# Projections of a hybrid decoder trunk: the order of the products over the two token halves

## The chip, the cores and the metric

The kernel runs on one core of one Trainium2 chip. The metric is the device time of one execution in microseconds, lower is better. Engines are PE (TensorE, the matrix engine; PEld is its weight load), DVE (VectorE), ACT (ScalarE), POOL (GpSimd) and SP (SyncE, which here only issues DMAs).

## The reference, cut to what matters

One step of a decoder trunk of two layers, for a prompt of 512 tokens and 8 samples of 8 tokens that share the weights (576 tokens). Each layer norms its input, projects it to 5648 columns, runs three branches on them (a state space branch with a convolution, a retention branch, a pooling branch), and projects their 2048 joined outputs back:

```python
h = rmsnorm(x, norm_w)
proj = jnp.einsum('bld,de->ble', h, w_in)
z, xbc, dt_raw, q, k, v, g_ret, u, g_pool = split_cols(proj, IN_SIZES)
...
mix = jnp.concatenate([y_ssd.astype(f32), y_ret.astype(f32), y_pool], axis=-1).astype(x.dtype)
x = x + jnp.einsum('ble,ed->bld', mix, w_out)
```

All is float32. The outputs are the normed x after the last layer and the new states of all branches.

## The kernel before, in words

**Units.** The two projections of a layer are cut into 60 units (`UNITS`), each with a 128 x 1024 block of weights: 44 for the input projection (values, queries, keys, convolution inputs, pooling inputs, gates; the 16 columns of dt are apart) and 16 for the output projection, which goes over 2048 inputs in two groups of 8 units. A unit's inputs are 1024 long, so it has 8 steps k of 128 (`KT`). Its output is 128 columns by 576 tokens, in two halves of 288 tokens (`HALF`), and each half has a PSUM bank of its own: `acc` has two pairs of banks, and a unit takes the pair of its parity (`acc_of`). While one unit is summed, the other pair is read out by ACT or DVE.

**Products.** To keep float32 accuracy in one pass each, weights and inputs are split into a high and a low part, rounded to the fast float32 form. `products(u, half, k)` (L558) issues the three products of one half and one step: high weights by high inputs (L564), high weights by low inputs (L565), low weights by high inputs (L566), all added into the half's bank. Each `pe.matmul` becomes a weight load and a matmul. ACT makes the high weights (L962) and DVE the low ones (L1250) of a unit from what SP has loaded, one unit ahead.

**Order.** PE's program is written out by hand. In the first units (`project_first` for units 0 and 1 of layer 0, interleaved, and `project_again` for unit 0 of layer 1) the order is: for each k, half 0 and then half 1, three products each. In all other units (`project`) it is: half 0 for all 8 steps, then half 1 for all 8 steps, 24 products each. `project_last` takes units 58 and 59 of layer 1 half by half. The last product of a unit raises `proj`; the readers of `acc` and the writers of the next weights wait for that.

**Waits and work in between.** `project` waits at its start for the split weights and for the bank pair to be read. Three kinds of unit also wait at each step for their inputs: the first unit on the normed input (`EARLY`, `h_lo`), the first output unit (`mix_lo`, written by DVE at L1654) and the ninth (`y_lo`). Between the products of some units, other matmuls of the branches are put in (`between` after step `at`, `then` after step `then_at`, counted through both halves from 0 to 15): retention's sample sums at 2 and 9 (`S_RST`), the state space branch's sample sums (`ssd_sums`, L746, read by DVE at L1491) at 7, 2 and 8, `ssd_norm_sum` at 4, two of `ret_norm_sum` (L834) at 12. The state space chunks, their turns and sums (`ssd_turn`, `ssd_y`), and the first two `ret_norm_sum`, stand between units.

Of the kernel before, what the change touches and what calls it, by code (L numbers as in the profile page):

```python
# [20 lines left out]
HALF = TOK // 2  # L21
KT = D_MODEL // P
# [25 lines left out]
EARLY = 5  # L48
# [3 lines left out]
OUT_CHUNKS = D_MODEL // P  # L52
# [78 lines left out]
def trunk(nc: bass.Bass, a):  # L131
    with ExitStack() as ctx:
        top = [(nc.sbuf_base + 63) // 64 * 64]

        def place(name, shape, dt=F32, at=None):
            size = 4
            for d in shape[1:]:
                size *= d
            off = top[0] if at is None else at
            t = nc.alloc_sbuf_tensor_at(name, shape, dt, offset=off)  # L140
            if at is None:
                top[0] = off + (size + 31) // 32 * 32
                assert top[0] <= nc.sbuf_usable_end, (name, top[0] - nc.sbuf_usable_end)
            return t
# [3 lines left out]
        def sem(name, per_layer=0):  # L148
            s = ctx.enter_context(nc.semaphore(name))
            each[s.num] = per_layer  # L150
            return s

        def counted(now):

            def of(signal, n, layer=None):
                return signal, n + each[signal.num] * (now() if layer is None else layer)

            return of
# [3 lines left out]
        w_hi = place("w_hi", [P, 2, KT, P], F32R)  # L162
        w_lo = place("w_lo", [P, 2, KT, P], F32R)
# [86 lines left out]
        def acc_of(unit):  # L250

            return acc[:, unit % 2, :, 0:HALF]

        def halves(ap):
            return ap.rearrange("p (a n) -> p a n", a=2)

        def cols(t):
            return slice(t * CH, t * CH + (CH if t < TILES - 1 else SMP))
# [8 lines left out]
        def strip(i):  # L267
            return slice(32 * i, 32 * (i + 1))
# [31 lines left out]
        h_lo = sem("h_split", KT)  # L300
# [58 lines left out]
        mix_lo = sem("mix_split", 8)  # L359
# [10 lines left out]
        y_lo = sem("ssd_out_split", KT)  # L370
# [20 lines left out]
        def whole(l, u):  # L391

            return l * UNITS + u

        def raw_h(part, j):

            return mix[:, j // 4, part, j % 4, :]
# [148 lines left out]
        def _(pe):  # L546
            l = 0
            of = counted(lambda: l)

            def operands(u, k, c):  # L550

                if u < EARLY:
                    return raw_h(0, k)[:, c], raw_h(1, k)[:, c]
                if U_OUT <= u < U_OUT + OUT_CHUNKS:
                    return mix[:, k // 4, 0, k % 4, c], mix[:, k // 4, 1, k % 4, c]
                return hin[:, 0, k, c], hin[:, 1, k, c]

            def products(u, half, k):  # L558

                unit = whole(l, u)  # L560
                out = acc_of(unit)[:, half, :]
                hi, lo = operands(u, k, slice(half * HALF, (half + 1) * HALF))
                wh, wl = w_hi[:, unit % 2, k, :], w_lo[:, unit % 2, k, :]
                pe.matmul(out, wh, hi, start=k == 0, stop=False)  # L564
                pe.matmul(out, wh, lo, start=False, stop=False)  # L565
                return pe.matmul(out, wl, hi, start=False, stop=k == KT - 1)  # L566

            def dt_parts(first, end):

                for half in range(2):  # L570
                    for k in range(first, end):
                        if half == 0 and l:
                            pe.wait_ge(*of(x_new, OUT_CHUNKS + k + 1, l - 1))
                        elif half == 0 and k % 2 == 0:
                            pe.wait_ge(*of(s_x[k // 2], 16))
                        r = strip(k % 4)
                        mm = pe.matmul(mb[r, half, 0:HALF], wdt[:, k, :], halves(x[:, k, :])[:, half, :],
                                       start=k < 4, stop=k >= 4)
                if end == KT:
                    mm.then_inc(dt_sum, 1)  # L580
# [9 lines left out]
            def project_first():  # L590

                pe.wait_ge(*of(dt_w_ok, 1))
                dt_parts(0, 2)
                for step in range(KT + LAG):
                    if step == LAG:
                        dt_parts(2, 4)
                    if step == KT + LAG - 1:
                        norm_sum(0)
                        dt_parts(4, KT)
                    for u, k in ((1, step - LAG), (0, step)):  # L600
                        if not 0 <= k < KT:
                            continue
                        if u == 0:
                            pe.wait_ge(*of(p_lo, k + 1))
                        if u == 0 and k == 0:
                            pe.wait_ge(w0_lo, 1)
                        elif k == (0 if u else KT // 2):
                            pe.wait_ge(*of(w_split, u + 1))
                        for half in range(2):
                            mm = products(u, half, k)  # L610
                        if k == KT - 1:
                            mm.then_inc(proj, 1)

            def project_again():

                pe.wait_ge(*of(dt_w_ok, 1))
                dt_parts(0, KT - 1)
                dt_parts(KT - 1, KT)
                pe.wait_ge(*of(w_split, 1))
                pe.wait_ge(*of(x_new, 2 * OUT_CHUNKS - 1, l - 1))  # L620
                for k in range(KT):
                    if k == KT // 2:
                        norm_sum(l)
                    pe.wait_ge(*of(p_lo, k + 1))
                    for half in range(2):
                        mm = products(0, half, k)
                mm.then_inc(proj, 1)

            def project(u, between=None, at=KT - 1, then=None, then_at=KT):

                pe.wait_ge(*of(w_split, u + 1))
                o = u - U_OUT
                if u == 1:
                    pe.wait_ge(*of(x_new, 2 * OUT_CHUNKS, l - 1))
                elif o < 2:
                    pe.wait_ge(*of(evac, u - 1))
                else:
                    pe.wait_ge(*of(x_new, o - 1))
                for half in range(2):
                    for k in range(KT):  # L640
                        if half == 0 and u == EARLY:
                            pe.wait_ge(*of(h_lo, k + 1))
                        if half == 0 and o == 0:
                            pe.wait_ge(*of(mix_lo, k + 1))
                        if half == 0 and o == OUT_CHUNKS:
                            pe.wait_ge(*of(y_lo, k + 1))
                        mm = products(u, half, k)
                        if half * KT + k == at and between is not None:
                            between()
                        if half * KT + k == then_at and then is not None:  # L650
                            then()
                mm.then_inc(proj, 1)

            def norm_sum(at):

                last = tmp[:, (KT - 1) % 2, :]
                if at:
                    pe.wait_ge(sq_all, at)
                    for half in range(2):
                        mm = pe.matmul(mb[:, 2 + half, 0:HALF], ones, halves(ssq[:, :])[:, half, :],  # L660
                                       start=True, stop=True)
                    mm.then_inc(nsum, 1)
                    return
                pe.wait_ge(*of(sq_add, KT - 1, at))
                for half in range(2):
                    pe.matmul(mb[:, 2 + half, 0:HALF], ones, halves(ssq[:, :])[:, half, :], start=True, stop=False)
                pe.wait_ge(*of(sqd, KT, at))
                for half in range(2):
                    mm = pe.matmul(mb[:, 2 + half, 0:HALF], ones, halves(last)[:, half, :], start=False, stop=True)
                mm.then_inc(nsum, 1)  # L670
# [218 lines left out]
            for l in range(DEPTH):  # L889
                if l == 0:  # L890
                    project_first()
                else:
                    project_again()
                for u in range(1, UNITS if l + 1 < DEPTH else UNITS - 2):
# [37 lines left out]
                    if u == S_STK:  # L932
                        pe.wait_ge(*of(tab_in, 16))
                        pe.wait_ge(*of(stk_ok, 1))
                        for t in range(TILES):
                            mm = pe.transpose(mb[:, t // 4, (t % 4) * 96:(t % 4 + 1) * 96], stk[:, cols(t)] if t < TILES - 1 else gm[0:96, 0, :],
                                              ident[0:96, 0:96])
# [1100 lines left out]
```

## Time and profile before

| what | value |
|---|---|
| median of 3 runs | 950.2 us (949.51 to 950.45) |
| the profiled execution: its time, its span | 950.12 us, 947.5 us |
| PE busy | 936.0 us, 99% of the span, 7928 matmuls |
| DVE busy | 683.9 us, 72% |
| ACT busy | 426.2 us, 45% |

The span is the time from the first to the last instruction. Matmuls are pipelined, and the profile models their ends: one that is shown as 0.29 us long may start 0.13 us after the one before it. The pace of a run of matmuls is therefore read from its starts.

### The profile page before, as it was taken

To read this page: it belongs to the slowest core of one execution; us is meant where nothing else is said; L and a number is where in the kernel's file an instruction comes from. 1 tells how busy PE (TensorE), PEld (TensorE's weight loads), DVE (VectorE), ACT (ScalarE), POOL (GpSimd) and SP (SyncE) were. 2 spreads that over 40 slices of the span, in tenths; PEclk is the share of its full clock that TensorE was granted. 3 is DMA by queue.
4 is the path that set the end of the run, shared out by engine and by line. 5 is a ranking of instruction groups with operands and counts; after the bars stand their busy time and mean duration, and the time that the engine had idled before them with its cause. 6 is when DMAs were issued, how large, how long until landed. Compare 5 with 4: busy or idle time off the path is not lost.

```text
span 947.5 us, 18763 instructions
## 1 busy us (share of the span) xinstructions
PE 936.0 (99%) x7928; PEld 890.6 (94%) x7928; DVE 683.9 (72%) x934; ACT 426.2 (45%) x714; POOL 43.5 (5%) x148
## 2 busy tenths in 40 slices
PE   9999999999999999999999999999999999999996
PEld 7999999999989889999999999999999988999996
DVE  6897778766986569674558877778689757786544
ACT  6432553325774145533343225532377643555243
POOL 0000101110010000000000001111101000000000
PEclk9999999999999999999999999999999999999999
DMA  7334212144335463423432342122423451652222
GB/s 279 106 125 134 69 67 67 53 127 141 109 90 174 139 230 126 141 80 114 133 128 72 131 145 68 46 68 69 161 90 122 134 194 61 225 204 73 87 71 100
DMA packets 38420, 112.54 MB, mean 119 GB/s; under 512 B 11104, under 2 KB 14048, under 8 KB 36928
## 3 DMA queue, kind: packets, MB, share of 16 engines
q1 hardware_dynamic: 37936, 109.87, 35.5%
q8 instruction: 62, 1.02, 0.5%
q0 software_dynamic: 256, 0.88, 0.3%
q10 hardware_dynamic: 144, 0.59, 0.2%
q14 instruction: 22, 0.18, 0.1%
HBM read 93.85 MB, written 17.47 MB: 118 GB/s over the span
## 4 chain that ended last, share of the span: by engine, by line
PE 90%; DVE 4%; ACT 4%; issue 1%; DMA 0%; SPq 0%; DVEq 0%; ACTq 0%
PE acc L564 26%; PE acc L566 25%; PE acc L565 25%; PE misc L709 1%; ACT decay L1054 1%; PE misc L695 1%; PE misc L762 1%; ACT w_hi L962 1%; PE misc L784 1%; DVE w_lo L1250 1%; PE acc L854 1%; PE misc L803 1%; PE misc L834 1%; ACT decay L1061 1%; PE misc L726 1%; DVE conv_out L1613 1%
## 5 line engine op out<-in xcount | busy, mean ns | idle before, releaser
L564 PE MATMUL acc<-hin,w_hi 128*128 128x288 f32 x1504 | 450.9, 300 | 0.3 <-DVE x L1698 0.3
L566 PE MATMUL acc<-hin,w_lo 128*128 128x288 f32 x1504 | 442.9, 295 | 0.0
L565 PE MATMUL acc<-hin,w_hi 128*128 128x288 f32 x1504 | 442.9, 294 | 0.0
L564 PEld LDWEIGHTS acc<-hin,w_hi 128*128 128x128 f32 x1504 | 282.1, 188 | 13.0 <-issue 11.3
L962 ACT ACTIVATE w_hi<-w_raw 128x1024 fp32r<-128x1024 f32 x119 | 125.7, 1056 | 366.4 <-PE acc L566 365.8
L565 PEld LDWEIGHTS acc<-hin,w_hi 128*128 128x128 f32 x1504 | 282.3, 188 | 0.4
L566 PEld LDWEIGHTS acc<-hin,w_lo 128*128 128x128 f32 x1504 | 282.1, 188 | 0.0
L1250 DVE TENSOR_TENSOR w_lo<-w_raw,w_hi 128x1024 fp32r<-128x1024 f32 x119 | 145.4, 1222 | 118.7 <-ACT w_hi L962 118.3
L564 PE MATMUL acc<-mix,w_hi 128*128 128x288 f32 x416 | 123.4, 297 | 0.7 <-DVE vT L1277 0.4
L566 PE MATMUL acc<-mix,w_lo 128*128 128x288 f32 x416 | 122.5, 295 | 0.0
L565 PE MATMUL acc<-mix,w_hi 128*128 128x288 f32 x416 | 122.5, 294 | 0.0
L564 PEld LDWEIGHTS acc<-mix,w_hi 128*128 128x128 f32 x416 | 78.0, 188 | 3.8 <-issue 2.5
L565 PEld LDWEIGHTS acc<-mix,w_hi 128*128 128x128 f32 x416 | 78.0, 188 | 0.1
L566 PEld LDWEIGHTS acc<-mix,w_lo 128*128 128x128 f32 x416 | 78.1, 188 | 0.0
L1358 DVE SCALAR_TENSOR_TENSOR conv_out<-halo,vec,conv_out 128x600 f32<-128x600 f32 x72 | 60.8, 844 | 2.5
L1054 ACT ACTIVATE decay<-decay,token_vecs 128x128 f32<-128x128 f32 (+1 forms) x160 | 47.8, 379 | 1.9
L1698 DVE TENSOR_TENSOR x<-x,acc 128x576 f32<-128x576 f32 x30 | 22.6, 754 | 28.8 <-PE acc L566 26.4
L966 ACT ACTIVATE mix<-x,vec 128x576 fp32r<-128x576 f32 x16 | 12.1, 772 | 38.7 <-DVE x L1698 34.5
L709 PE MATMUL misc<-decay,xdt 128*64 128x128 f32 (+1 forms) x320 | 27.3, 266 | 0.0
L981 ACT ACTIVATE tmp<-x 128x576 f32<-128x576 f32 x22 | 14.8, 679 | 25.1 <-DVE x L1698 12.2
L709 PEld LDWEIGHTS misc<-decay,xdt 128*64 128x64 f32 (+1 forms) x320 | 19.4, 136 | 6.8 <-issue 6.8
L1405 DVE TENSOR_TENSOR xdt<-misc,token_vecs 128x1024 f32<-128x1024 f32 x10 | 12.2, 1225 | 18.8 <-PE misc L686 18.6
(226 smaller groups left out, 1053.5 us busy)
## 6 DMA issues: line engine op xcount, KB each, us to landing
w_raw<-in_w SPq DMA_DIRECT2D x119, 512.0 KB, 3.6
decay<-cum_rows SPq DMA_DIRECT2D x8, 1024.0 KB, 7.1
h<-in_ssm SPq DMA_DIRECT2D x16, 512.0 KB, 6.2
out_ssm_s<-h SPq DMA_DIRECT2D x16, 512.0 KB, 6.0
x<-in_x SPq DMA_DIRECT2D x7, 576.0 KB, 7.1
x_kept<-x SPq DMA_DIRECT2D x4, 576.0 KB, 3.0
x<-x_kept SPq DMA_DIRECT2D x4, 576.0 KB, 6.1
out_y<-x SPq DMA_DIRECT2D x8, 288.0 KB, 2.4
```

The lines of the kernel that those rows point to most:

```text
L564: pe.matmul(out, wh, hi, start=k == 0, stop=False)
L565: pe.matmul(out, wh, lo, start=False, stop=False)
L566: return pe.matmul(out, wl, hi, start=False, stop=k == KT - 1)
L709: mm = pe.matmul(dst[r, :], xdt[0:n, h * HD:(h + 1) * HD], decay[0:n, t % 2, h, 0:n], start=True, stop=not inter)
L962: go(act(w_hi[:, unit % 2, :, :], w_raw[:, unit % RAW, :, :], ACT.Copy), w_hid, unit + 1, 0)
L966: go(act(raw_h(0, j), x[:, j, :], ACT.Copy, scale=vec[:, V_NW + j:V_NW + j + 1]), p_hi, j + 1, at)
L981: go(act(tmp[:, j % 2, :], x[:, j, :], ACT.Square), sqd, j + 1, at)
L1054: go(act(m, m, ACT.Relu, scale=-1.0, bias=tokv[0:n, t, h:h + 1]))
L1250: go(V.tensor_tensor(w_lo[:, unit % 2, :, :], w_raw[:, unit % RAW, :, :], w_hi[:, unit % 2, :, :].bitcast(F32), ALU.subtract), w_split, un ...
L1358: ins = V.scalar_tensor_tensor(out=o, in0=h[:, c:c + CVO], scalar=w[c], in1=o, op0=ALU.mult, op1=ALU.add)
L1405: go(V.tensor_tensor(heads(xdt[:, :]), src, dt_b, ALU.mult))
L1698: go(V.tensor_tensor(halves(x[:, m, :]), halves(x[:, m, :]), acc_of(whole(l, u)), ALU.add), x_new, o + 1)
```

## The change

In `project`, the loop over halves outside and steps inside becomes a loop over steps alone. In it and in the first units, a new function issues the six products of a step, each of the three on half 0 and then on half 1, whose bank is the other of the unit's pair. Places for work in between, counted through 16, are halved and counted through the 8 steps.

```diff
+            def both_products(u, k):
+
+                unit = whole(l, u)
+                wh, wl = w_hi[:, unit % 2, k, :], w_lo[:, unit % 2, k, :]
+                two = [(acc_of(unit)[:, half, :], *operands(u, k, slice(half * HALF, (half + 1) * HALF)))
+                       for half in range(2)]
+                for out, hi, lo in two:
+                    pe.matmul(out, wh, hi, start=k == 0, stop=False)
+                for out, hi, lo in two:
+                    pe.matmul(out, wh, lo, start=False, stop=False)
+                for out, hi, lo in two:
+                    mm = pe.matmul(out, wl, hi, start=False, stop=k == KT - 1)
+                return mm
...
-                        for half in range(2):
-                            mm = products(u, half, k)
+                        mm = both_products(u, k)
...
-                    for half in range(2):
-                        mm = products(0, half, k)
+                    mm = both_products(0, k)
...
-                for half in range(2):
-                    for k in range(KT):
-                        if half == 0 and u == EARLY:
-                            pe.wait_ge(*of(h_lo, k + 1))
-                        if half == 0 and o == 0:
-                            pe.wait_ge(*of(mix_lo, k + 1))
-                        if half == 0 and o == OUT_CHUNKS:
-                            pe.wait_ge(*of(y_lo, k + 1))
-                        mm = products(u, half, k)
-                        if half * KT + k == at and between is not None:
-                            between()
-                        if half * KT + k == then_at and then is not None:
-                            then()
+                for k in range(KT):
+                    if u == EARLY:
+                        pe.wait_ge(*of(h_lo, k + 1))
+                    if o == 0:
+                        pe.wait_ge(*of(mix_lo, k + 1))
+                    if o == OUT_CHUNKS:
+                        pe.wait_ge(*of(y_lo, k + 1))
+                    mm = both_products(u, k)
+                    if k == at // 2 and between is not None:
+                        between()
+                    if k == then_at // 2 and then is not None:
+                        then()
```

The first two replacements are in `project_first` and `project_again`, the third in `project`. `project_last` is as it was.

## Rows read from the trace of the kernel before

**Rows 1.** The page's head: span, and busy time of PE and DVE.
```profile
span 947.5 us, 18763 instructions
PE 936.0 (99%) x7928; PEld 890.6 (94%) x7928; DVE 683.9 (72%) x934; ACT 426.2 (45%) x714; POOL 43.5 (5%) x148
```

**Rows 2.** The page's chain that ended last, by engine.
```profile
PE 90%; DVE 4%; ACT 4%; issue 1%; DMA 0%; SPq 0%; DVEq 0%; ACTq 0%
```

**Rows 3.** Waits: who waited for whom, us in total, times, longest.
```profile
ACT w_hi L962 <- PE acc L566: 365.8, 86, 10.0
```

**Rows 4.** PE by stretch: bounds, length, busy (count), granted clock, DMA share, GB/s.
```profile
34.00:200.00 166.00, 166.00 (x1617) 1.00 0.29 88
200.00:300.00 100.00, 99.86 (x843) 1.00 0.41 131
300.00:400.00 100.00, 99.64 (x751) 1.00 0.44 156
400.00:500.00 100.00, 100.00 (x762) 1.00 0.36 113
500.00:700.00 200.00, 200.00 (x1888) 1.00 0.31 98
700.00:800.00 100.00, 99.72 (x844) 1.00 0.39 126
800.00:900.00 100.00, 99.77 (x737) 1.00 0.41 140
900.00:938.00 38.00, 37.71 (x282) 1.00 0.15 45
```

**Rows 5.** The page's groups: the three products that read hin.
```profile
L564 PE MATMUL acc<-hin,w_hi 128*128 128x288 f32 x1504 | 450.9, 300 | 0.3 <-DVE x L1698 0.3
L566 PE MATMUL acc<-hin,w_lo 128*128 128x288 f32 x1504 | 442.9, 295 | 0.0
L565 PE MATMUL acc<-hin,w_hi 128*128 128x288 f32 x1504 | 442.9, 294 | 0.0
```

**Rows 6.** PE's timeline (start us, us): an output unit's half 0, half 1, next unit.
```profile
377.28 0.29 PE L564 MATMUL acc<-mix,w_hi 128*128 128x288 f32 x1
...
380.44 0.29 PE L564 MATMUL acc<-mix,w_hi 128*128 128x288 f32 x1
...
383.64 0.29 PE L564 MATMUL acc<-mix,w_hi 128*128 128x288 f32 x1
```

**Rows 7.** PE's timeline: unit 0 of layer 1 (first two rows), unit 1's halves, unit 2.
```profile
480.60 0.30 PE L564 MATMUL acc<-mix,w_hi 128*128 128x288 f32 x1
...
483.00 0.29 PE L564 MATMUL acc<-mix,w_hi 128*128 128x288 f32 x1
...
483.40 0.30 PE L564 MATMUL acc<-mix,w_hi 128*128 128x288 f32 x1
...
486.56 0.30 PE L564 MATMUL acc<-mix,w_hi 128*128 128x288 f32 x1
...
489.76 0.29 PE L564 MATMUL acc<-mix,w_hi 128*128 128x288 f32 x1
```

**Rows 8.** PE's timeline: units 0 and 1 of layer 0, first and last of 58.
```profile
13.73 0.29 PE L564 MATMUL acc<-mix,w_hi 128*128 128x288 f32 x1
...
21.33 0.29 PE L564 MATMUL acc<-mix,w_hi 128*128 128x288 f32 x1
```

**Rows 9.** PE in the stretch of rows 8, columns as in rows 4.
```profile
13.40:21.40 8.00, 8.00 (x62) 1.00 0.82 318
```

**Rows 10.** Timeline of PEld and DVE around the fourth state sum and the branch sum.
```profile
343.88 0.31 PEld L746 LDWEIGHTS misc<-xdt_to_end,b_tok_seq 32*128 32x128 f32 x8 [0.46 <-DVE h L1491]
347.72 1.78 PEld L834 LDWEIGHTS misc<-tmp,tab 128*128 128x128 f32 x8
...
341.35 2.48 DVE L1491 TENSOR_TENSOR h<-h,misc 128x512 f32<-128x512 f32 x4
345.09 2.48 DVE L1491 TENSOR_TENSOR h<-h,misc 128x512 f32<-128x512 f32 x4 [1.26 <-PE misc L746]
```

**Rows 11.** Timeline: DVE's low parts of mix, and the first output unit's first product.
```profile
370.61 2.76 DVE L1654 TENSOR_TENSOR mix<-qk,mix 128x576 fp32r<-128x576 f32 x4
...
370.92 0.30 PE L564 MATMUL acc<-mix,w_hi 128*128 128x288 f32 x1
```

## The prediction

> **What bounds the kernel now.** I began with the busy shares [rows 1]: PE is busy for 936.0 of 947.5 us, DVE, the next, for 683.9. The chain that ended last says the same from the other side: 90% of it is PE, 4% DVE, 4% ACT [rows 2]. The other engines wait for PE and not it for them: ScalarE alone waits 365.8 us for projections to end [rows 3]. So the span is nearly the sum of what PE issues, and I looked for the little that is not. Between 34 and 938 us all idle time of PE lies in four stretches of 100 us, 0.14 + 0.36 + 0.28 + 0.23 = 1.01 us [rows 4], and 0.29 us in the last units, which the change leaves alone. An edit to the order of products can therefore do two things: change the pace at which PE takes them, or touch that 1 us.
>
> The pace is the main thing. The loops issue 2 layers x 60 units x 8 steps x 6 products = 5760 projection products (the trace holds all; those that read hin are in [rows 5]). A product is shown as 294 to 300 ns long, but they overlap; what counts is the distance from start to start, and that I read from the timeline. In an output unit of layer 0, half 0 starts at 377.28, half 1 at 380.44, the next unit at 383.64 [rows 6]: 3.16 us for the 24 products of half 0 (131.7 ns each) and 3.20 us for those of half 1 (133.3 ns). The pattern is general: the first ordinary unit of layer 1 gives 3.16 us (483.40 to 486.56) and 3.20 us (486.56 to 489.76) [rows 7]. So one half in one bank is taken 1.6 ns faster than the other, in runs of 24, and why, no row says.
>
> **The change, part by part.** It adds and removes no instruction: every product with its weight load stays, each of them reads the same operands and writes the same place, and both halves' sums are still finished at the end of the unit, where the one signal to the readers stands. No DMA is moved, and no queue is passed. What changes is the order in 115 ordinary units (2 to 59 of layer 0, 1 to 57 of layer 1) from two runs of 24 products in one bank to a bank change at each product, and in three first units (240 - 96 = 144 products; the last two units, 96 products, keep their order) from a bank change after every third.
>
> First, the pace with bank changes. No stretch of before changes bank at every product. The nearest are the first units, which change after every third. In unit 0 of layer 1, 18 products from 480.60 to 483.00 take 2.40 us, 133.3 ns each [rows 7]; in units 0 and 1 of layer 0, 57 products from 13.73 to 21.33 take 7.60 us, again 133.3 ns [rows 8]. Half of these are half-0 products, and they don't show 131.7. That is the telling comparison: same operand tile, same shape, 0.4 us apart in the trace, half 0 loses its 1.6 ns as soon as its runs are three long. Nor do those rows show a product that comes sooner or later for being the first in the other bank.
>
> So I take 133.3 ns for all products. A unit then takes 48 x 133.3 = 6.40 us in place of 3.16 + 3.20 = 6.36: +0.04 us, and 115 x 0.04 = +4.6 us. The 144 products of the first units run at 133.3 already: 0.
>
> The bounds. Below: all 48 products at half 0's 131.7 ns, 6.32 us a unit, 115 x -0.04 = -4.6 us. In between: each product keeps its own half's pace, 0. Above: if half 0's gain did survive in the short runs, the stretch of [rows 7] would hold, per six products, two distances at 131.7, two at 133.3 and two across banks, 800 - 530 = 270 ns, 135 ns for each crossing; with every distance a crossing, 48 x 135 = 6.48 us a unit, +0.12, and 115 x 0.12 = +13.8 us. I take +4.6, because it is what the nearest rows measure directly, twice.
>
> The same weights now stand in the array for two products in a row (four for the high part). In before the first and second product of a step share theirs already, each with its own weight load, and L565 is no shorter than L566 [rows 5]: 0.
>
> Clock: over 13.4 to 21.4 us, with a bank change after every third product, the granted clock is 1.00 [rows 9], the upper of its two levels, and so it is in [rows 4]. A rule speaks against the change here: the Trainium skill, "TensorE: Matmul & The Clock Gate", section "A second HAM failure mode: psum-queue depth-cycling", says that cycling through PSUM banks in each iteration made PE pause between groups until its clock fell and rose again. By that rule the projections would lose time at the lower level; by the rows of this trace the term is 0. The sum goes by the rows.
>
> Second, the waits inside a unit. Three kinds of unit wait for their input at each step k (h_lo, mix_lo, y_lo); a step now lasts 0.80 us where half 0 passed it in 0.40. The closest race is the first output unit: DVE writes four low parts from 370.61, 2.76 us long, done at 373.37, while PE, which entered at 370.92 [rows 11], comes to its last step 21 x 0.1317 us later, at 373.69. Now that step comes at 370.92 + 42 x 0.1333 = 376.5. Cover grows from 0.3 to 3.1 us; as there was no stall, the gain is 0.
>
> Third, the work put in between. It now follows whole steps: at 2, 4, 8 and 12 it comes after 12, 18, 30 and 42 products where it came after 9, 15, 27 and 39, so 3 products or 0.4 us later; at 7 and 9 it stays. One such place stalls now: the fourth state sum waits 0.46 us at PEld for DVE and starts at 343.88 [rows 10]. Coming 0.4 us later it finds its input ready, but starts some 0.1 us later than now; DVE, already waiting for it, ends at 345.09 + 2.48 = 347.57 and then 0.1 later, and next late is the branch sum, which waits for that and starts at 347.72 today, while PE gets there 0.3 us sooner. The stall moves on, net 0 within 0.1 us a layer.
>
> Last, a slower PE eats into the 1.01 us of idle time, where it is DVE and ACT that are late: between 0 and -1.0 us. Units between two such waits are few, so each shrinks by little: -0.3.
>
> **Sum:** 4.6 - 0.3 = +4.3 us on the profiled execution's 950.12 us (span 947.5 and 2.6 around it), 954.4. The median of the runs, 950.2, stands 0.08 above that execution, which I neglect.
>
> **Rivals.** *No change* (0.18): the 1.6 ns belong to where half 0's columns or bank lie and go with each product, whatever its neighbours. For it: the two paces hang on the half alone, in every unit. Against: half 0's products in the first units don't have it. Time: 950.12 - 0.3, about 950.
>
> *Faster* (0.16), the other side: the mechanism is a turnaround in PSUM. Products that add to the bank that the one before still writes lose a little, and alternate banks let each one start at 131.7 ns. For it: one pace of the two is met already, and no row shows strict alternation. Against: crossings cost 133 in [rows 7, 8]. Price: -4.6 us, 945.5; it decides if crossings come out under 132.5 ns, the mean of the two halves.
>
> *A crossing costs more* (0.09): the 135 ns of the upper bound, 950.12 + 13.8 = 964. Against: the starts in [rows 7] are evenly 0.40 us a step, with no longer distance at a crossing that I can see.
>
> *The clock falls* (0.03): PE pauses at crossings until the granted clock goes to 1.2 GHz, at which a pace set by the clock doubles, 133 to 267 ns. The 5520 products take 736 us, so each tenth of them at that level adds 74 us: beyond 1020. Against: [rows 9]. The rule of the Trainium skill named above would act in this way.
>
> **How the numbers follow.** The forecast, 133.3 ns, has 0.54; its own range is 952.5 to 956. The range of 945 to 960 takes in no change and the gain, and the lower half of the dearer crossing; it leaves out the clock's fall and the rest, under 1 in 10, and giving up the gain as well would leave out over 2 in 10. About 0.2% (1.9 us) can be told from no change. Faster by more: 0.16; within: 0.18; slower: 0.54 + 0.09 + 0.03 = 0.66.
>
> **What would show it.** Right: starts 133.3 ns apart in all ordinary units, 6.40 us from unit to unit, no difference between even and odd products, the granted clock at 1.00, the idle time of PE between 34 and 938 us still near 1 us. The forecast is wrong if a unit takes 6.36 us or less (no change, or the turnaround is real), or if distances alternate with some at 135 or more. If units take 6.40 us and the time still doesn't rise, the idle time paid for it, and my -0.3 was the bad term.

## The result, and the profile after

The changed kernel takes 952.38 us (median of 11 runs, 952.08 to 953.22). The kernel before takes 949.68 us (11 runs, 948.85 to 951.01). The ratio is 1.0028, 95% interval 1.0020 to 1.0036: slower by 2.7 us, 0.28%. The forecast was 4.3 us slower.

The first fence is the page of the changed kernel: span, busy time of each engine, the shares of the chain that ended last, and the groups that answer to [rows 5] and to the high weights that ScalarE makes. The three product lines L564, L565, L566 of before are L575, L577, L579 here.

```profile
span 950.1 us, 18763 instructions
...
PE 939.5 (99%) x7928; PEld 893.8 (94%) x7928; DVE 683.9 (72%) x934; ACT 426.5 (45%) x714; POOL 43.7 (5%) x148
...
PE 98%; DVE 1%; ACT 0%; issue 0%; DVEq 0%; ACTq 0%
...
L575 PE MATMUL acc<-hin,w_hi 128*128 128x288 f32 x1472 | 322.5, 301 | 0.0
...
L579 PE MATMUL acc<-hin,w_lo 128*128 128x288 f32 x1472 | 314.7, 295 | 0.0
...
L577 PE MATMUL acc<-hin,w_hi 128*128 128x288 f32 x1472 | 314.6, 295 | 0.0
...
L973 ACT ACTIVATE w_hi<-w_raw 128x1024 fp32r<-128x1024 f32 x119 | 125.7, 1057 | 369.2 <-PE acc L579 368.3
```

Against [rows 1] the number of instructions is the same, DVE is busy for the same 683.9 us, and PE for 3.5 us more (939.5 against 936.0); the span grew by 2.6. The time shown for one product, 294 to 301 ns, is what it was in [rows 5] to within 1 ns: it holds the overlap with the neighbours and says nothing of the pace. The busy sum of a group does not either: 450.9 us against 322.5 looks like a gain, and is only that two products of one line now stand side by side, overlap, and have the time they share counted once. ScalarE still waits for projections, 368.3 us where it was 365.8 [rows 3]. The chain goes back over PE for 98% where [rows 2] had 90%; that is another path along the same span, and not 8% of time.

The second view is PE by stretch: bounds, length, busy time and count, granted clock, DMA share, GB/s. These are the four stretches of [rows 4] that had idle time.

```profile
200.00:300.00 100.00, 99.88 (x842) 1.00 0.40 131
300.00:400.00 100.00, 99.77 (x750) 1.00 0.44 156
...
700.00:800.00 100.00, 99.76 (x844) 1.00 0.37 121
800.00:900.00 100.00, 99.89 (x734) 1.00 0.41 140
```

Idle time is 0.12 + 0.23 + 0.24 + 0.11 = 0.70 us, where it was 1.01: 0.31 less. The granted clock is 1.00. So PE in sum waits no longer, and the added time lies in the pace of the products.

That pace is in PE's timeline (start us, duration us; x2 is two products of one line in a row, one for each half). The last seven rows are of the unit of [rows 6]: its first five pairs, the start of its fifth step, and the start of the next unit.

```profile
184.06 0.54 PE L575 MATMUL acc<-hin,w_hi 128*128 128x288 f32 x2
...
184.96 0.42 PE L575 MATMUL acc<-hin,w_hi 128*128 128x288 f32 x2
185.22 0.42 PE L577 MATMUL acc<-hin,w_hi 128*128 128x288 f32 x2
...
189.12 0.42 PE L577 MATMUL acc<-hin,w_hi 128*128 128x288 f32 x2
...
200.00 0.42 PE L579 MATMUL acc<-hin,w_lo 128*128 128x288 f32 x2
...
201.60 0.42 PE L579 MATMUL acc<-hin,w_lo 128*128 128x288 f32 x2
...
377.87 0.43 PE L575 MATMUL acc<-mix,w_hi 128*128 128x288 f32 x2
378.14 0.42 PE L577 MATMUL acc<-mix,w_hi 128*128 128x288 f32 x2
378.40 0.43 PE L579 MATMUL acc<-mix,w_lo 128*128 128x288 f32 x2
378.68 0.42 PE L575 MATMUL acc<-mix,w_hi 128*128 128x288 f32 x2
378.94 0.43 PE L577 MATMUL acc<-mix,w_hi 128*128 128x288 f32 x2
...
381.07 0.43 PE L575 MATMUL acc<-mix,w_hi 128*128 128x288 f32 x2
...
384.27 0.43 PE L575 MATMUL acc<-mix,w_hi 128*128 128x288 f32 x2
```

From 377.87 to 381.07 and from there to 384.27 are 3.20 us for 24 products each: 133.3 ns, and 6.40 us for the unit, where [rows 6] had 3.16 and 3.20. This is the step that the forecast was made of. From 200.00 to 201.60 it is the same pace, 12 products in 1.60 us. One place is not: from 184.96 to 189.12 are 32 products in 4.16 us, 130.0 ns each, a pace that no row of before showed. It holds for the 42 products that follow retention's second sample sum, and again for 42 at 648.93 in layer 1. Order, shapes and granted clock there are those of every other unit.

To see the whole, I took all starts of projection products in both traces, some 5600 distances under 160 ns. A distance goes from one start to the next, and I count it to the half of the product that it follows: where runs of the two halves meet in the kernel before, half 0's last product is followed by 130.4 ns and half 1's last by 133.5, so a distance goes with the product before it. Before: 131.68 ns for half 0 and 133.36 for half 1, 132.52 together, 741.57 us in sum. After: 131.23 and 134.82, 133.02 together, 744.53 us in sum.

So the even pace of 133.3 ns is a mean of two. Half 0's products keep their short distance, and half 1's have grown by 1.5 ns. In the unit shown, the single distances begin 131, 140, 131, 131, 132, 140, 130, 131, after half 0 and half 1 by turns: every second product of half 1 is followed by 140 ns. In the rows above this makes the pairs 0.27, 0.26, 0.28 and 0.26 us apart. Of all distances after half 1, two in five are near 140 ns, and the others have a mean of 131.1.

The pace adds 0.50 ns a product, 2.8 us (the sums differ by 2.97, because one distance more is under 160 ns). The start of the last product on PE moved from 940.15 to 942.75, +2.60. Beside the pace stand two terms: the first product starts 0.38 us earlier, at 8.00 in place of 8.38, and all longer distances, at other work and at stalls, are 188.55 us in sum where they were 188.54.

The last view of this part is the timeline of PEld and DVE around the fourth state sum and the branch sum (idle time before, and who ended it, in brackets), for [rows 10].

```profile
344.53 0.31 PEld L757 LDWEIGHTS misc<-xdt_to_end,b_tok_seq 32*128 32x128 f32 x8 [0.17 <-DVE h L1502]
348.34 1.75 PEld L845 LDWEIGHTS misc<-tmp,tab 128*128 128x128 f32 x8 [0.32 <-issue]
...
341.87 2.48 DVE L1502 TENSOR_TENSOR h<-h,misc 128x512 f32<-128x512 f32 x4
345.74 2.48 DVE L1502 TENSOR_TENSOR h<-h,misc 128x512 f32<-128x512 f32 x4 [1.39 <-PE misc L757]
```

The state sum's stall fell from 0.46 to 0.17 us, and the branch sum, which had none, has 0.32. DVE waited 0.13 us longer for the state sum, 1.39 against 1.26. The profile puts the 0.32 down to no engine, but the branch sum starts 0.12 us after the end of the DVE instruction before it (345.74 + 2.48 = 348.22). So the stall moved on to the next one late.

### The profile page after: what moved, and what is told of

It reads as the page before. It is cut to its first block, busy times and chain, and to the rows that moved or that the text cites. A ratio compares the mean times of both kernels' runs of the same rounds, so it can differ in the third digit from the quotient of the medians.

```text
span 950.1 us, 18763 instructions
## 1 busy us (share of the span) xinstructions
PE 939.5 (99%) x7928; PEld 893.8 (94%) x7928; DVE 683.9 (72%) x934; ACT 426.5 (45%) x714; POOL 43.7 (5%) x148
## 4 chain that ended last, share of the span: by engine, by line
PE 98%; DVE 1%; ACT 0%; issue 0%; DVEq 0%; ACTq 0%
PE acc L575 27%; PE acc L579 26%; PE acc L577 26%; PE misc L720 2%; PE misc L706 1%; PE misc L723 1%; PE misc L773 1%; PE misc L692 1%; PE misc L757 1%; PE misc L795 1%; PE misc L845 1%; PE acc L865 1%; PE misc L814 1%; PE misc L737 1%; PE misc L792 1%; PE misc L776 1%
## 5 line engine op out<-in xcount | busy, mean ns | idle before, releaser
L575 PE MATMUL acc<-hin,w_hi 128*128 128x288 f32 x1472 | 322.5, 301 | 0.0
L579 PE MATMUL acc<-hin,w_lo 128*128 128x288 f32 x1472 | 314.7, 295 | 0.0
L577 PE MATMUL acc<-hin,w_hi 128*128 128x288 f32 x1472 | 314.6, 295 | 0.0
L973 ACT ACTIVATE w_hi<-w_raw 128x1024 fp32r<-128x1024 f32 x119 | 125.7, 1057 | 369.2 <-PE acc L579 368.3
L575 PEld LDWEIGHTS acc<-hin,w_hi 128*128 128x128 f32 x1472 | 235.9, 189 | 12.6 <-issue 10.8
L577 PEld LDWEIGHTS acc<-hin,w_hi 128*128 128x128 f32 x1472 | 236.9, 189 | 0.0
L579 PEld LDWEIGHTS acc<-hin,w_lo 128*128 128x128 f32 x1472 | 236.7, 188 | 0.0
L575 PE MATMUL acc<-mix,w_hi 128*128 128x288 f32 x416 | 90.0, 298 | 0.4 <-DVE vT L1288 0.4
L579 PE MATMUL acc<-mix,w_lo 128*128 128x288 f32 x416 | 89.1, 296 | 0.0
L577 PE MATMUL acc<-mix,w_hi 128*128 128x288 f32 x416 | 89.0, 295 | 0.0
L575 PEld LDWEIGHTS acc<-mix,w_hi 128*128 128x128 f32 x416 | 66.8, 189 | 3.6 <-issue 3.0
L577 PEld LDWEIGHTS acc<-mix,w_hi 128*128 128x128 f32 x416 | 67.0, 189 | 0.0
L579 PEld LDWEIGHTS acc<-mix,w_lo 128*128 128x128 f32 x416 | 67.0, 189 | 0.0
L992 ACT ACTIVATE tmp<-x 128x576 f32<-128x576 f32 x22 | 14.8, 678 | 25.3 <-DVE x L1709 12.2
L1416 DVE TENSOR_TENSOR xdt<-misc,token_vecs 128x1024 f32<-128x1024 f32 x10 | 12.2, 1224 | 19.0 <-PE misc L697 18.8
```

The lines of the kernel that those rows point to most:

```text
L579: mm = pe.matmul(out, wl, hi, start=False, stop=k == KT - 1)
L973: go(act(w_hi[:, unit % 2, :, :], w_raw[:, unit % RAW, :, :], ACT.Copy), w_hid, unit + 1, 0)
L992: go(act(tmp[:, j % 2, :], x[:, j, :], ACT.Square), sqd, j + 1, at)
L1416: go(V.tensor_tensor(heads(xdt[:, :]), src, dt_b, ALU.mult))
```

## The experiments

Two things were to be told apart. The forecast said that a bank change brings every product to 133.3 ns. The rivals said that the pace goes with a half, by its bank or by where its columns lie, or that alternate banks are a gain. The kernels of before and after were edited in one place each. The pace given for each kernel is worked out as above, from all its starts, each distance counted to the half that it follows. Where no interval is given, a time is one run, beside one run of the kernel before on the same chip; 21 runs of the kernel before lie between 948.98 and 951.85, so these single times decide little, and the paces are what is compared.

**Is it the bank?** The kernel before, with the two halves' banks exchanged and all else in place. The readers still take the first bank for half 0, so the two halves of the tokens change places in the outputs; the last two units keep their banks.

```diff
-                out = acc_of(unit)[:, half, :]
+                out = acc_of(unit)[:, half if l == DEPTH - 1 and u >= UNITS - 2 else 1 - half, :]
```

> The kernel before with the two PSUM banks of a unit exchanged: half 0 is summed in the second bank and half 1 in the first (the readers still take the first bank for half 0, so the two halves of the tokens change places in the outputs); the last two units keep theirs. Theories on the 1.6 ns between the halves (131.7 and 133.3 ns from start to start). Bank: it goes with the bank, half 0 then takes 3.20 us and half 1 3.16. Columns: it goes with where the columns of a half lie in SBUF, so half 0 stays at 3.16 and half 1 at 3.20. Sequence (mine): what matters is that runs of 24 products are kept, so also 3.16 and 3.20, in either place. The time is that of before, 949.7, by all three.

Measured: 949.02 us, beside 950.67 of the kernel before. The timeline shows half 0, half 1 and the next unit of the unit of [rows 6]:

```profile
377.05 0.29 PE L564 MATMUL acc<-mix,w_hi 128*128 128x288 f32 x1
...
380.21 0.29 PE L564 MATMUL acc<-mix,w_hi 128*128 128x288 f32 x1
...
383.41 0.29 PE L564 MATMUL acc<-mix,w_hi 128*128 128x288 f32 x1
```

Again 3.16 and 3.20 us; over all starts 131.68 and 133.35 ns, unchanged. The fast half is half 0 in either bank. The bank plays no part in it.

**Is it where the columns lie?** The kernel before, with a table of 384 bytes a partition put between the weights and the inputs in SBUF, the memory that holds these tiles. The inputs move as a whole; `hin`, which stood ahead of the weights, now stands behind them, and the tiles that it passes all have sizes that are multiples of 256 bytes. Half 1's columns start 1152 bytes after half 0's, which is 4.5 x 256, and a step's inputs are 9 x 256 bytes and its weights 512. So the distance from a step's weights to its inputs, counted modulo 256, is the same in all steps of a unit: 0 for half 0 and 128 for half 1. This edit makes it 128 and 0.

```diff
-        hin = place("hin", [P, 2, KT, TOK], F32R)
         w_raw = place("w_raw", [P, RAW, KT, P])
         w_hi = place("w_hi", [P, 2, KT, P], F32R)
         w_lo = place("w_lo", [P, 2, KT, P], F32R)
+        vec = place("vec", [P, V_N])
+        hin = place("hin", [P, 2, KT, TOK], F32R)
...
-        vec = place("vec", [P, V_N])
```

> The kernel before with the tiles hin and mix, from which all products read their inputs, 384 bytes further up in SBUF, the weights where they were: half 0 then begins where half 1 began modulo 256 bytes, and the other way round. Columns: the halves exchange their paces, half 0 takes 3.20 us and half 1 3.16, the time stays at 949.7. Bank and sequence: half 0 stays at 3.16 us, half 1 at 3.20.

Measured: 951.69 us, beside 950.67. The same three starts:

```profile
377.31 0.30 PE L564 MATMUL acc<-mix,w_hi 128*128 128x288 f32 x1
...
380.51 0.29 PE L564 MATMUL acc<-mix,w_hi 128*128 128x288 f32 x1
...
383.67 0.29 PE L564 MATMUL acc<-mix,w_hi 128*128 128x288 f32 x1
```

The paces have changed places: 3.20 us for half 0 and 3.16 for half 1, and over all starts 133.39 and 131.69 ns. The gain of 1.7 ns belongs to the place of the columns.

**Against the weights, or in itself?** The same table, put ahead of inputs and weights, so that all move by 384 bytes together.

```diff
+        vec = place("vec", [P, V_N])
         hin = place("hin", [P, 2, KT, TOK], F32R)
...
-        vec = place("vec", [P, V_N])
```

> The kernel before with hin, mix and the weights all 384 bytes further up, so that inputs and weights keep their distance modulo 256 bytes but not their places. Absolute place (the start of a half modulo 256 bytes sets its pace): the halves exchange paces as in the shift of hin and mix alone, half 0 takes 3.20 us, half 1 3.16. Place against the weights: half 0 stays at 3.16 and half 1 at 3.20. The time is 949.7 by both.

Measured: 949.98 us, beside 949.70. The same three starts:

```profile
377.54 0.29 PE L564 MATMUL acc<-mix,w_hi 128*128 128x288 f32 x1
...
380.69 0.30 PE L564 MATMUL acc<-mix,w_hi 128*128 128x288 f32 x1
...
383.89 0.29 PE L564 MATMUL acc<-mix,w_hi 128*128 128x288 f32 x1
```

3.15 and 3.20 us, and over all starts 131.69 and 133.34 ns, as in the kernel before. What counts is the distance between the inputs and the weights.

**What bounds the pace at all?** The kernel before, with 256 columns in place of 288 in steps 1 to 7; it leaves out the last 32 tokens of each half in those steps.

```diff
-                out = acc_of(unit)[:, half, :]
-                hi, lo = operands(u, k, slice(half * HALF, (half + 1) * HALF))
+                n = HALF if k == 0 else 256
+                out = acc_of(unit)[:, half, 0:n]
+                hi, lo = operands(u, k, slice(half * HALF, half * HALF + n))
```

> The kernel before with 256 columns in place of 288 in the products of steps 1 to 7 (step 0 keeps 288): the last 32 tokens of each half miss 7 of 8 steps of each unit. If the pace is bound by the columns that stream through the array, 132.5 ns fall by 32/288 to 118 in 7 of 8 steps, a unit takes 5.75 us in place of 6.36, and 115 units give 70 us: 880 us, unless other engines become the bound. If it is bound by what each product costs whatever its width (the weight load of the next one), units stay near 6.3 us and the time at 945 to 950. In between if both take part.

Measured: 895.09 us, beside 950.67. The unit of [rows 6], one line number further down:

```profile
357.33 0.29 PE L565 MATMUL acc<-mix,w_hi 128*128 128x288 f32 x1
...
360.24 0.30 PE L565 MATMUL acc<-mix,w_hi 128*128 128x288 f32 x1
...
363.13 0.30 PE L565 MATMUL acc<-mix,w_hi 128*128 128x288 f32 x1
```

2.91 and 2.89 us; over all starts 120.79 and 120.31 ns. On average a product lost 32 x 7/8 = 28 columns, and its distance fell from 132.52 to 120.55, by 0.43 ns a column. At that price 288 columns are 123 of the 132.5 ns. So the pace is set mostly by the columns, and what the distance decides is a part of the few ns above them. The weight load, one per product as before, sets no floor that would show at 120 ns. At this width half 1 is the faster one, by 0.5 ns, at the same distances from the weights: the order of the two places found at 288 columns doesn't hold at every width. The time fell by 55.6 us where the pace alone would give about 67, because PE is now idle for 12.2 us between 34 and 886 us, where it was idle for 1.3 us between 34 and 938.

**Does the place still matter in the new order?** The changed kernel with the same table between weights and inputs (the edit of the second experiment).

> The changed kernel with the same shift of hin and mix. Sequence: a bank change at each product costs the fast pace wherever the tiles lie, 533 ns for each four products (133.3 each) and 952.4 us. Columns: the pattern of four distances (131, 131, 132, 140 ns) becomes another one, and the time moves by up to 3 us either way.

Measured: 952.42 us, beside 950.67. Over all starts the mean is 133.05 ns, as in the changed kernel, and the two distances have changed places: 134.89 ns after half 0, now at 128, and 131.21 after half 1, now at 0. So in the new order too the short distance goes with the place of the columns, and with no half or bank. But the 130.0 ns turn up in other places: in unit 21 of layer 0, at 633.61, and in a run of 120 products from 481.65. The timeline has unit 1 of layer 1 in that run:

```profile
484.99 0.42 PE L575 MATMUL acc<-mix,w_hi 128*128 128x288 f32 x2
...
488.11 0.42 PE L575 MATMUL acc<-mix,w_hi 128*128 128x288 f32 x2
...
491.23 0.42 PE L575 MATMUL acc<-mix,w_hi 128*128 128x288 f32 x2
```

3.12 us for 24 products, where its unit 45 of layer 0 takes 3.20. One stream of the same instructions runs in one of two rhythms. In the single starts, the fast one repeats distances of 128 and 132 ns or of 129 and 131, the slow one 131, 131, 132 and 140.

**Is it the change at each product, or any alternation?** The changed kernel with a bank change after every third product, as in the first units of before.

```diff
                 for out, hi, lo in two:
                     pe.matmul(out, wh, hi, start=k == 0, stop=False)
-                for out, hi, lo in two:
                     pe.matmul(out, wh, lo, start=False, stop=False)
-                for out, hi, lo in two:
                     mm = pe.matmul(out, wl, hi, start=False, stop=k == KT - 1)
```

> The changed kernel with the products of a step in the old order, three on half 0 and then three on half 1, so that ordinary units change columns and bank after every third product as the first units did before. Sequence (a fast half keeps its pace only in longer runs): 133.3 ns a product, 6.40 us a unit, the time within 1 us of the changed kernel's 952.4. Columns alone (each product has the pace of its own half's place in SBUF, whatever stands beside it): 132.5 ns, 6.36 us, 949.7.

Measured: 953.22 us, beside 949.70. The starts of unit 45, its fifth step and the next unit:

```profile
378.63 0.30 PE L575 MATMUL acc<-mix,w_hi 128*128 128x288 f32 x1
...
381.83 0.30 PE L575 MATMUL acc<-mix,w_hi 128*128 128x288 f32 x1
...
385.03 0.30 PE L575 MATMUL acc<-mix,w_hi 128*128 128x288 f32 x1
```

3.20 and 3.20 us, and over all starts 133.16 and 133.33 ns. The pace of [rows 7, 8] holds in every unit as soon as they are built like those, and here half 0 does lose its gain. The distances add up to 745.64 us, 1.1 more than the changed kernel's 744.53 and 4.1 more than before; the single times, 3.5 us apart, agree with that and wouldn't show it alone.

**Other distances.** The edit of the second experiment with smaller tables moves the inputs by other amounts: `exp_last` (64 bytes) in the kernel before and in the changed one, `head_vec` (32 bytes), both (96 bytes), and `vec` with `exp_last` (448 bytes, 192 modulo 256) in the changed one. The first is

```diff
-        hin = place("hin", [P, 2, KT, TOK], F32R)
...
+        el = place("exp_last", [P, HEADS])
+        hin = place("hin", [P, 2, KT, TOK], F32R)
...
-        el = place("exp_last", [P, HEADS])
```

> The kernel before with hin and mix 64 bytes further up modulo 256 in place of 128: the halves begin at 192 and 64 where they began at 128 and 0. If blocks of 128 bytes count, half 0 keeps 3.16 us and half 1 3.20; if the pace changes gradually with the place, both lie between; if only a start at a multiple of 256 is slow, both are at 3.16 and the time falls by 4.5 us to 945.

Measured, on the kernel before: 950.39 us, beside 949.70. The unit of [rows 6]:

```profile
377.92 0.30 PE L564 MATMUL acc<-mix,w_hi 128*128 128x288 f32 x1
...
381.10 0.29 PE L564 MATMUL acc<-mix,w_hi 128*128 128x288 f32 x1
...
384.30 0.30 PE L564 MATMUL acc<-mix,w_hi 128*128 128x288 f32 x1
```

3.18 and 3.20 us; over all starts 132.01 ns at distance 64 and 133.22 at 192. In runs of 24 this is no better than before.

> The changed kernel with the same shift of 64 bytes. If only a start at a multiple of 256 bytes is slow, products change between two fast places and take 131.7 ns or less, 6.32 us a unit, 943; if a change of place from product to product is what costs, 133.3 ns and 952 as without the shift.

Measured, on the changed kernel: 947.91 us, beside 949.70, and over all starts 132.15 ns after half 0 and 132.25 after half 1. Neither of the two paces expected came. Here the same distances, used in turn, come out below the mean of their own runs, (132.01 + 133.22) / 2 = 132.62, whereas 0 and 128 in turn, at 133.02, came out above theirs, 132.52. The same kernel was measured again, together with the other three distances.

> The changed kernel with hin and mix 64 bytes further from the weights modulo 256, as in the earlier look, now timed. The pace of 132.2 ns seen there is worth 5520 x 0.8 ns = 4.5 us against the changed kernel and 0.3 ns, 2 us, against the kernel before: 948, a ratio of 0.998 to before, and its interval below 1. If the single look was chance, the ratio is that of the changed kernel, 1.003.

Measured: 947.66 us (median of 11 runs, 947.23 to 948.43), beside 949.38 of the kernel before (21 runs). The ratio is 0.9979, 95% interval 0.9970 to 0.9988: faster than the kernel before, and so than the changed one. Its page and its timeline (unit 45, fifth step, next unit):

```profile
span 945.9 us, 18763 instructions
...
PE 935.1 (99%) x7928; PEld 889.2 (94%) x7928; DVE 683.7 (72%) x934; ACT 426.4 (45%) x714; POOL 43.5 (5%) x148
```

```profile
376.82 0.43 PE L575 MATMUL acc<-mix,w_hi 128*128 128x288 f32 x2
...
380.00 0.43 PE L575 MATMUL acc<-mix,w_hi 128*128 128x288 f32 x2
...
383.17 0.43 PE L575 MATMUL acc<-mix,w_hi 128*128 128x288 f32 x2
```

3.18 and 3.17 us, 6.35 for the unit. The instructions are those of the changed kernel, which has 6.40 there; only the places of tiles in SBUF differ.

```diff
+        hvec = place("head_vec", [HEADS, 2])
+        hin = place("hin", [P, 2, KT, TOK], F32R)
```

> The changed kernel with a distance of 32 bytes for half 0 (and 160 for half 1). If the pace follows the distance gradually, between 133.3 (distance 0 and 128) and 132.2 (64 and 192): 950 us. If only even steps of 64 count, as at 0: 952.

Measured, 32 bytes: 953.53 us (4 runs), ratio 1.0042, 1.0028 to 1.0056; over all starts 134.73 ns after half 0 and 131.89 after half 1, 133.31 together.

```diff
+        el = place("exp_last", [P, HEADS])
+        hvec = place("head_vec", [HEADS, 2])
+        hin = place("hin", [P, 2, KT, TOK], F32R)
```

> The same with 96 bytes for half 0 (and 224 for half 1). Gradually: between 132.2 (64 and 192) and 133.3 (128 and 0), 950 us; in steps of 64: as at 64, 948.

Measured, 96 bytes: 953.46 us (4 runs), ratio 1.0040, 1.0026 to 1.0053; 134.55 and 132.11 ns, 133.33 together. Both this and 32 bytes are slower than either value expected for them: the pace doesn't change gradually between 0 and 64, nor in steps of 64.

```diff
+        vec = place("vec", [P, V_N])
+        el = place("exp_last", [P, HEADS])
+        hin = place("hin", [P, 2, KT, TOK], F32R)
```

> The same with 192 bytes for half 0 and 64 for half 1, the two distances of the shift by 64 with the halves exchanged. If the two distances set the pace, 132.2 ns and 948 as there; if the order of the two in a pair matters too, another pace, between 130 and 133.3.

Measured, 448 bytes: 948.02 us (10 runs), ratio 0.9984, 0.9975 to 0.9993; 132.21 and 132.23 ns, as with 64. In all of these the small tables leave their old places, so the tiles behind those move too; the two kernels with 64 and 192, which move quite different tables, agree in mean pace to 0.02 ns (132.20 and 132.22).

All of it in one table, distances modulo 256 bytes and ns from the start of a product of that half to the next start:

| distance of half 0, half 1 | in runs of 24: half 0, half 1 | in turn at each product: half 0, half 1 (mean) |
|---|---|---|
| 0, 128 | 131.68, 133.36 (before) | 131.23, 134.82 (133.02, after) |
| 128, 0 | 133.39, 131.69 | 134.89, 131.21 (133.05) |
| 64, 192 | 132.01, 133.22 | 132.16, 132.25 (132.20) |
| 192, 64 | not run | 132.21, 132.23 (132.22) |
| 32, 160 | not run | 134.73, 131.89 (133.31) |
| 96, 224 | not run | 134.55, 132.11 (133.33) |

## Why the prediction was right, and where it was off

**The pace with bank changes.** The number of this step came out nearly, and its reading didn't hold. It took 133.3 ns for all products from the two stretches that change bank after every third. That very pattern in all units gave 133.24 ns, with half 0 at 133.16. In the new order a unit does take 6.40 us, but half 0 doesn't lose its gain: the next start comes 131.23 ns after its products, and 134.82 after half 1's, where those had 133.36. The forecast named as a sign of being right that even and odd products don't differ, and as a sign of being wrong that distances alternate with some at 135 or more; by these signs its reading was wrong. That the mean of the two, 133.02, lies near the pace of a different pattern is luck as far as these runs tell.

The words "bank change" name the wrong thing as well. The bank swap shows that banks have no part in half 0's gain; the exchange by 128 bytes and the joint move show that its cause is the distance between inputs and weights, and the exchange in the changed kernel shows the same for the long distances. Why half 1's products grow by 1.5 ns when the two distances alternate, no run tells.

**The size.** This is the term that was mis-sized: 115 x 0.04 = +4.6 us took every product at 133.3 ns, and the measured pace adds 2.8. Rounding is 0.1 of it: 48 x (133.33 - 132.52) ns is 0.039 us a unit. The rest lies in the starts. After an interruption by other work the first ten distances are 17 ns short of 133.3 in sum, and with 74 such runs of products that is 1.28 us. In runs of 48 the mean is 132.93 ns (132.80 to 133.28, the fast ones aside), while long runs without an interruption, of 432 and some 600 products, have 133.28 and 133.30. And the two runs of 42 at 130.1 ns give 0.27 us, some of it among those first ten. My rows could not show the first: they are starts to 10 ns over few products, and I multiplied a difference of 40 ns between rounded starts by 115.

**Idle time.** I took -0.3 us, and the four stretches have 0.31 less.

**Work in between.** The state sum was said to lose its stall and the branch sum to gain one, net 0. The stalls are 0.46 and 0 before, 0.17 and 0.32 after. It was said that the state sum would find its input ready; it still waits 0.17 us. The forecast's net of 0 agrees with these to 0.03 us.

**The same weights twice.** Taken at 0. After a half-1 product the next start comes 134.81 ns later where the next product has the same weights (the first pair of a step), and 134.64 and 135.03 where it has others: nothing was gained by products that share them.

**The clock.** Taken at 0, and the granted clock is 1.00 in every stretch shown, with a bank change at 5520 products. The rule weighed against it (the Trainium skill, "TensorE: Matmul & The Clock Gate", section "A second HAM failure mode: psum-queue depth-cycling") speaks of pauses of PE between groups; here PE's idle time in the four stretches went down, from 1.01 to 0.70 us, and no fall is seen.

**The rivals.** *No change* had the right cause in it, that the gain lies in where half 0's columns are and goes with each product; for half 0 that holds in runs of 24, 131.68 ns, and in turn, 131.23, but not in runs of three, 133.16. It is wrong for half 1, which in turn gets slower. *Faster, by a turnaround in PSUM*: exchanging banks changes nothing, and products that change bank come no sooner on average. Yet a faster version exists, at other distances. *A dearer crossing*, 135 ns for each, isn't seen: six products take 0.80 us, and a crossing from half 0 to half 1 takes 131.23 ns. But those from half 1 to half 0 take 134.82, two in five of them 140; the first units of before don't alternate product by product, so the rows could not show this.

**What stays open.** Why the distance matters, why one stream can run at 130.0 or 133.3 ns, and what picks the rhythm. What a bank change costs by itself is not shown: in every kernel with alternation, bank and columns change together. That the distance counts modulo 256 is not tested as such. It fits the kernel before, where the distance grows by a multiple of 256 from step to step and half 0's even and odd steps have 131.83 and 131.53 ns; but with 64 bytes, in runs, half 1's have 132.76 and 133.70. Both halves at distance 0 would be the natural next kernel; it needs padding in the inputs and wasn't run.

## What to carry to other kernels

When PE is the bound, read its pace from starts over long runs, and read it separately for everything that differs (half, bank, neighbours), at single starts: busy sums and shown durations hide differences of a per cent, and the time of a whole unit hides that two kinds of product differ. Before an order of products is judged, move its tiles by some tens of bytes against each other: here 64 bytes were worth 4.7 us (952.38 against 947.66, two sets of runs), more than the order itself, while 32 and 96 bytes cost 1.1 us (953.53 and 953.46). A pace measured on a stretch with a pattern like the new one came near here, but for another reason than was thought; and its difference to today's should be taken over a whole trace, not over one unit, before it is multiplied.

## What was not expected of the hardware

- The pace of back-to-back 128x288 float32 products depends on the distance in SBUF between the weights and the inputs: 131.68 ns at 0 and 133.36 at 128 modulo 256 bytes, whatever the bank, and unchanged when both move together.
- Two distances in turn don't give the mean of their paces: 0 and 128 give 133.0, 64 and 192 give 132.2, where their own runs have 132.5 and 132.6. In turn, 0 keeps 131.2 ns and 128 goes up to 134.8.
- The same stream of products can run in two rhythms, 130.0 or 133.3 ns, and stay in one for 120 products.
- Exchanging the two banks changes no pace, and a product of half 1 in the changed kernel is followed no sooner by one with the same weights (134.81 ns) than by one with others (134.64 and 135.03).
